# Spreading the choice of experts over sixteen slots, and loading gate columns inside wider tiles

## The diff under test

The choice of step s is divided over five slots: the two halves go to slots 11 and 15 of the step s - 2, the pairs, places and experts to slots 3, 7 and 9 of the step s - 1. Both halves for step 1 are done ahead of the loop. In block 2, the gate columns that stand beside tile 0's and tile 6's columns are loaded with them, so that those tiles are 8 and 6 columns wider. ScalarE copies them to the gate tile, which VectorE now zeroes ten slots earlier; tiles 2 and 8, which reuse the place of tiles 0 and 6, wait for those copies. The three separate loads are gone.

```diff
-        X2, Y2 = PROJ_SB + 7680, PROJ_SB + 10752
+        X2, Y2 = PROJ_SB + 7680, PROJ_SB + 10800
...
+        GATES_WITH = {0: 2 * ML_H, 6: FOX_H}
+
+        def loaded_2(t):
+
+            return view(X2 if t % 2 == 0 else Y2, KD, TILES_2[t][1] + GATES_WITH.get(t, 0))
+
         def tile_2(t):
-            at = X2 if t % 2 == 0 else Y2
-            return view(at, KD, TILES_2[t][1])
+            return loaded_2(t)[:, :, 0:TILES_2[t][1]]
...
         def load_w_2(sync, t):
             after(sync, in2_summed, t - 1)
+            if t in (2, 8):
+                sync.wait_ge(w_g_placed, 1 if t == 2 else 2)
...
-            sync.dma_start(tile_2(t), w_in_2[:, :, c0:c0 + n]).then_inc(w_2_loaded[t % 2], 16)
-
-        def load_w_g(sync):
-            sync.wait_ge(gates_zeroed, 1)
-            for c0, n, at in ((FF0, FOX_H, 0), (MF0, ML_H, MF), (MI0, ML_H, NG + MF)):
-                sync.dma_start(w_g_a[:, :, at:at + n], w_in_2[:, :, c0:c0 + n]).then_inc(w_g_loaded, 16)
+            sync.dma_start(loaded_2(t), w_in_2[:, :, c0:c0 + n + GATES_WITH.get(t, 0)]).then_inc(w_2_loaded[t % 2], 16)
+
+        def place_w_g(act, t):
+            n = TILES_2[t][1]
+            act.wait_ge(w_2_loaded[0], w_2_count(t))
+            act.wait_ge(gates_zeroed, 1)
+            for at, to, w in ((0, NG + MF, ML_H), (ML_H, MF, ML_H)) if t == 0 else ((0, 0, FOX_H),):
+                ins = nc.scalar.copy(w_g_a[:, :, to:to + w], loaded_2(t)[:, :, n + at:n + at + w])
+            ins.then_inc(w_g_placed, 1)
...
                 if t == 8:
-                    pe.wait_ge(w_g_loaded, 48)
+                    pe.wait_ge(w_g_placed, 2)
...
+            if slot == I0 + 7:
+                place_w_g(act, 0)
+            if slot == I0 + 6 * KD + 2:
+                place_w_g(act, 6)
...
-            if slot == I0 + 2 * KD:
+            if slot == I0 + 6:
                 dve.wait_ge(sc_summed, 2 * PH)
                 nc.vector.memset(w_g_a, 0.0).then_inc(gates_zeroed, 1)
...
                 for t in range(2, len(TILES_2)):
-                    if t == 5:
-                        load_w_g(sync)
                     load_w_2(sync, t)
...
+                CHOICE = ((-5, lambda s: choose_half(s, 0)), (-1, lambda s: choose_half(s, 1)), (3, choose_pairs),
+                          (7, choose_places), (9, choose_experts))
...
+                choose_half(1, 0)
+                choose_half(1, 1)
                 for i in range(STEPS + 1):
-                    s = i + AHEAD
...
-                        if s < STEPS:
-                            if j in (0, 2):
-                                choose_half(s, j // 2)
-                            if j == 4:
-                                choose_pairs(s)
-                            if j == 6:
-                                choose_places(s)
-                            if j == 8:
-                                choose_experts(s)
+                        for at, choose in CHOICE:
+                            if (i * PK + j - at) % PK == 0 and 1 <= (s := (i * PK + j - at) // PK + 1) < STEPS:
+                                choose(s)
```

More of the change, by code:

```diff
@@ L1518, in program @@
         OUT_ROW = [*range(KFOX), *range(KFOX + KML, KD), *range(KFOX, KFOX + KML)]
+        GATES_WITH = {0: 2 * ML_H, 6: FOX_H}
+        def loaded_2(t):
+            return view(X2 if t % 2 == 0 else Y2, KD, TILES_2[t][1] + GATES_WITH.get(t, 0))
         def tile_2(t):
-            at = X2 if t % 2 == 0 else Y2
-            return view(at, KD, TILES_2[t][1])
+            return loaded_2(t)[:, :, 0:TILES_2[t][1]]
         w_g_a, w_mq_a = view(Q_T, KD, 2 * NG), view(X2, KD, ML_W)
-        w_g_loaded = sem("w_g_loaded")
+        w_g_placed = sem("w_g_placed")
         w_out_a = [view(X2, 3, D), view(Y2, 3, D), view(W_Q, 2, D)]
```

## What the kernel has to compute

```python
sc = jnp.einsum('thcd,chnd->thcn', q, sub_keys)          # two halves c, 128 keys each
top_s, top_i = lax.top_k(sc, k)                          # k = 16, per half
cand_s = top_s[:, :, 0, :, None] + top_s[:, :, 1, None, :]
cand_i = top_i[:, :, 0, :, None] * PEER_N_KEYS + top_i[:, :, 1, None, :]
best_s, best_pos = lax.top_k(cand_s.reshape(TOKEN_BLOCK, PEER_HEADS, k * k), k)
idx = jnp.take_along_axis(cand_i.reshape(...), best_pos, axis=-1)
g = jax.nn.softmax(best_s, axis=-1)
pre = jnp.einsum('td,thkd->thk', xt, u[idx])
coef = g * jax.nn.gelu(pre, approximate=False)
return jnp.einsum('thk,thkd->td', coef, v[idx])
...
proj = hn @ w_in                                         # block 2
fq, fk, fv, ff, mq, mk, mv, mi, mf, mo, bq, bk, bv = jnp.split(proj, idx, axis=-1)
```

## Where the time went without the edit

| what | value |
|---|---|
| runs (us) | 2606.64, 2595.35, 2606.78; median 2606.64 |
| profiled execution (us) | 2598.01, span 2596.2 |
| busy | PE 81%, VectorE 67%, GpSimd 40%, ScalarE 23% of the span |
| gathers (software queue) | 536.94 MB, 54.5% of 16 DMA engines over the span |
| other loads (hardware queue) | 138.13 MB, 16.0% |

### One profiled run, no edit

One profiled execution on the slowest core, in us unless ns is written; L12 is line 12 of the kernel. 1 busy time (PEld: TensorE's weight loads), 2 busy tenths in 40 slices (PEclk: granted clock), 3 DMA queues, 4 the chain that ended last, 5 costly groups with the idle time before them and its releaser, 6 DMA issues. The chain is left out here.

```text
span 2596.2 us, 25381 instructions
## 1 busy us (share of the span) xinstructions
PE 2093.9 (81%) x7625; PEld 1323.4 (51%) x7625; DVE 1729.6 (67%) x3556; ACT 605.9 (23%) x1394; POOL 1036.9 (40%) x1083
## 2 busy tenths in 40 slices
PE   4985856887776977687887977877877799799999
PEld 4963544444332433343543433333337764688887
DVE  4856437987777876777676788778747462544565
ACT  2134312442222221112211232322221230211121
POOL 0000014656666776766775666666740000000000
PEclk8995887989887989888998988888988887899999
DMA  5741037999899999999999999999984300333222
GB/s 174 276 171 65 17 122 255 361 338 369 324 350 384 378 378 399 404 399 386 385 397 352 403 401 365 353 365 369 373 283 152 106 1 0 113 97 97 81 82 97
DMA packets 266857, 676.48 MB, mean 261 GB/s; under 512 B 25725, under 2 KB 114162, under 8 KB 266738
## 3 DMA queue, kind: packets, MB, share of 16 engines
q0 software_dynamic: 147456, 536.94, 54.5%
q1 hardware_dynamic: 119282, 138.13, 16.0%
HBM read 672.87 MB, written 2.10 MB: 260 GB/s over the span
## 5 line engine op out<-in xcount | busy, mean ns | idle before, releaser
L2189 PE MATMUL bank<-arena 128*128 128x512 f32 x1536 | 813.1, 663 | 161.9 <-DMA arena<-in_peer_v,arena 80.8
L2419 DVE SCALAR_TENSOR_TENSOR arena<-arena,h_ps 128x1024 f32<-128x1024 f32 x512 | 613.2, 1217 | 166.5 <-DMA arena<-in_peer_u,arena 113.8
L2152 POOL DMA_INDIRECT arena<-in_peer_v,arena x512 | 507.0, 990 | 337.6 <-issue 130.4
L2152 POOL DMA_INDIRECT arena<-in_peer_u,arena x512 | 514.6, 1005 | 224.4 <-issue 148.2
L2189 PEld LDWEIGHTS bank<-arena 128*128 128x128 f32 x1536 | 303.8, 211 | 515.5 <-issue 372.8
L2432 DVE SCALAR_TENSOR_TENSOR x<-arena,x 128x1024 f32<-128x1024 f32 x128 | 164.5, 1285 | 47.7 <-DMA arena<-in_peer_v,arena 27.8
L2273 ACT ACTIVATE arena<-ident,arena 128x128 f32<-128x128 f32 x384 | 136.1, 393 | 65.3 <-PE bank L2189 37.3
L142 DVE CAST parts<-arena 128x2048 fp32r<-128x2048 f32 (+4 forms) x60 | 68.1, 1136 | 114.9 <-DMA arena<-in_w_gate_up 73.1
L1453 PE MATMUL bank<-hT,arena 128*128 128x256 f32 x512 | 122.2, 394 | 19.3 <-DMA arena<-in_peer_w_q 17.2
L144 DVE TENSOR_TENSOR parts<-arena,parts 128x2048 fp32r<-128x2048 f32 (+4 forms) x60 | 126.7, 2111 | 4.5
L1453 PEld LDWEIGHTS bank<-hT,arena 128*128 128x128 f32 x512 | 101.4, 199 | 47.0 <-DMA arena<-in_peer_w_q 17.8
(11 more groups left out here) (413 smaller groups left out, 3426.4 us busy)
## 6 DMA issues: line engine op xcount, KB each, us to landing
arena<-in_w_in SPq DMA_DIRECT2D x16, 1536.0 KB, 6.6
arena<-in_w_ada SPq DMA_DIRECT2D x12, 2048.0 KB, 10.0
arena<-in_w_gate_up SPq DMA_DIRECT2D x44, 512.0 KB, 5.0
arena<-in_peer_w_q SPq DMA_DIRECT2D x16, 1024.0 KB
arena<-in_w_down SPq DMA_DIRECT2D x22, 512.0 KB, 3.5
arena<-in_peer_u,arena POOLq DMA_INDIRECT x512
arena<-in_peer_v,arena POOLq DMA_INDIRECT x512
arena<-in_w_in SPq DMA_DIRECT2D x8, 1024.0 KB
```

Source lines behind the costliest of these rows:

```text
L2152: nc.gpsimd.indirect_dma_start(out=ring[:, n % R, :], out_offset=None, in_=a[table][0], in_offset=bass.IndirectOffsetOnAxis(ap=expert[:, s ...
L2189: ins = nc.tensor.matmul(psum[half][:, :], diag[:, m % R, :], v_ring[:, n % R, half * 512:(half + 1) * 512], start=(s % PH == 0 and j == 0 ...
L2419: nc.vector.scalar_tensor_tensor(out=u_ring[:, n % R, :], in0=u_ring[:, n % R, :], scalar=1.0, in1=h_ps[:, :], op0=ALU.mult, op1=ALU.mult, ...
```

## A guess before measuring

The prediction took the gathers of expert rows to bound the kernel where the change acts. From 2606.64 us it took 6 for the gate columns and 8 for the choice, giving 2592.6; it predicted 2592 us, 2574 to 2605 in 8 of 10 cases.

## On the chip

The kernel now needs 0.52% more time.

| | median (us) | ratio to before | 95% interval |
|---|---|---|---|
| before | 2597.26 | 1 | |
| the change | 2614.25 | 1.0052 | 1.0035 to 1.0069 |

The change made the kernel slower by half a per cent, about 13.5 us (0.0052 x 2597.26). The medians are over all runs and the ratio leaves out disturbed ones, so the two differ a little. The profiled execution of after took 2616.42 us.

What follows compares the result with a forecast made beforehand.

Steps and rivals of the forecast that it cites:

- That the gathers bound the loop, and only a stretch in which they run empty costs: Where the change acts: gathers of expert rows fill the DMA engines at 400 GB/s; only stretches running empty cost time.
- The gate columns, counted as 6 us gained: Block 2's three small loads ahead of TensorE's next tile: removing them gains 5 us, plus 1 us for a slower recovery.
- The choice, counted as 8 us gained in the attention's steps: Some nine steps with block 1's attention: choosing earlier saves 8 us of 44 us lost as gathers fall to 204 GB/s.
- a fifth of the gaps: Steps with block 1's attention: about a fifth of 9 x 4.9 = 44 us would be regained, so 8 us.
- the sum: Whole kernel: 2606.64 us less 6 for the gate columns and 8 for the choice, 2592.6 us.
- The strongest rival in the prediction: Attention steps: VectorE's stalls leave the choice no gain, its earlier score wait eats gate gain; about 2602 us, no separate chance.

## Review

### Why the prediction was wrong

**The main cause of the slower time** is that two pieces of the choice came to stand directly ahead of the copies of block 1's attention keys in VectorE's program (the loop over the experts has 32 steps of 16 slots). VectorE works in program order, and TensorE waits for each key copy (two in a step, in slots 3 and 11) before it goes on to the expert values. The pairs (3.2 us) moved from slot 4, behind the copy, to slot 3, ahead of it; the next head's first half (1.8 us) moved to slot 11. Over the 16 key copies, VectorE's busy time between a slot's product and the end of its key copy grew from 15.5 to 55.4 us. Where nothing else delayed the copy, TensorE's idle time ahead of it grew by about these pieces: from 3.11 to 6.41 us in slot 3 of step 1 with the pairs alone moved, and from 4.51 to 6.92 us in slot 11 of step 2 in the whole change. Moving the pairs from slot 4 to slot 3 in the kernel before, and nothing else, took it to 1.0074 of its time (1.0044 to 1.0105), about as slow as the whole change (1.0052, 1.0035 to 1.0069). Putting the choice behind the attention's work within the same slots brought the change back to 1.0015, moving just the two pieces one slot on to 1.0012, and keeping the old places only while the attention runs made it faster than before, 0.9957 (0.9930 to 0.9984). What the half in slot 11 costs without the pairs wasn't run.

**That the gathers bound the loop, and only a stretch in which they run empty costs: right.** In step 2 of the changed kernel a TensorE that had idled 6.92 us (4.51 before) for the key copy in slot 11 was late with the values; GpSimd waited 4.00 us for a free place in the ring of `v` tiles, and the gathers fell to 12 GB/s for two microseconds where the kernel before had 373. A delay of TensorE thus reaches the gathers, although TensorE isn't the bound.

**The gate columns, counted as 6 us gained: the mechanism right, the size not settled.** The 17.5 us stop of TensorE ahead of block 2's tile 5 is gone, and the gathers no longer fall to 189 GB/s there; they stay at 399 GB/s or more. With this part alone the kernel took 0.9986 of the time (0.9965 to 1.0007), about 3.6 us less (0.0014 x 2597.26) and at most 9. So it isn't shown that the small ScalarE copies and the earlier zeroing cost anything.

**The choice, counted as 8 us gained in the attention's steps: wrong, and this is the step that failed.** The prediction said that "with the halves done a step ahead and the pairs one slot earlier" a fifth of the gaps would close. Alone, the spread choice took 1.0084 of the time (1.0053 to 1.0114), about 22 us more (0.0084 x 2597.26). The prediction looked at who waits for the choice (ScalarE's softmax) and not at who waits for the VectorE work that now comes after it. The trace of before had shown both: in step 5 the key copy at 647.43 us ended an idle time of TensorE of 9.08 us (most of it VectorE's own standstill), just ahead of the pairs. An earlier slot for the pairs was taken as a gain; it is the loss. Apart from this, the sum started from 2606.64 us, the median of three runs; over 42 runs it is 2597.26 us.

**A long idle time of TensorE costs more than itself.** In step 2, after idling 5.09 us ahead of the key copy in slot 3 instead of 2.26, TensorE took 3.60 us for four value products instead of 1.94, at a granted clock of 0.50 (1.2 GHz) instead of 1.00; from the start of the transposes to the end of these products it is 5.9 us against 3.1 (502.48 to 508.34, and 494.30 to 497.41). The Trainium skill, in "TensorE: Matmul & The Clock Gate", Part 1, says that the lower clock is the default and that activity releases it. The trace agrees: 1.00 after 2.26 us of idling, 0.50 after 5.09. The change didn't bring this in: in the same step of the kernel before the clock fell to 0.50 as well, after 4.51 us of idling. Most of those 5.09 us aren't the pairs' either; VectorE stood still for 3.95 us of them after the pairs were done. How much of the 22 us is the clock's wasn't measured by itself.

**The strongest rival in the prediction fell too.** It had VectorE wait for the last scores, because the gate tile is zeroed ten slots sooner, and the choice give back nothing, for about 2602 us. The step with that wait, step 18, took 50.8 us with the gate part alone and 48.1 before, far from the size of the loss, that kernel isn't slower, and the choice didn't just give back nothing: it cost.

**What stays open.** With the order turned round, or the two pieces moved, the change still stood at 1.0015 (0.9986 to 1.0043) and 1.0012 (0.9980 to 1.0043), above the kernel that keeps the old places during the attention, 0.9957 (0.9930 to 0.9984); the first interval lies just clear of the last, the second touches it. So something of the spreading probably still costs when the key copies come first. Where it costs isn't shown. At the slot 11 copies of steps 1 to 3 TensorE still idled 5.9 us with the order turned round and 5.1 us with the pieces moved, against 4.5 in the kernel before. But in the single profiled executions most of the difference lies behind step 9, when block 1's attention is over: 1081.3 and 1078.3 us there against 1065.7, and 453.5 and 462.9 up to it against 457.6. (Turning the order round also put the choice behind block 2's work there.) The halves ahead of the loop and the pieces in slots 7, 9 and 15 weren't tried by themselves. Nor is it settled whether the spread choice in the later steps gains by itself: 0.9957 with it and 0.9986 without overlap.

### What to carry to other kernels

When work moves to another slot of an engine that runs in program order, list what then comes after it in that slot and who waits for that; a piece of 3.2 us moved by one slot cost 0.74% here. Within a slot, put first what another engine waits for, and work with slack last. Spread work only over the steps whose slots are free of such waits: the same spreading cost 0.84% over all steps (without the gate part), and no cost was seen where it was kept to the steps beyond the attention's.

### What the runs showed of the hardware

- Three narrow loads of 16, 16 and 24 KB held SyncE's queue for 23.60 us, one of them for 13.0 us, while the DMA engines moved 397 GB/s, mostly gathers. The page counts 266857 DMA packets before and 263737 after: 3,120 packets fewer, for the same 676.48 MB.
- VectorE stands still for 0.6 to 6.4 us in the changed kernel (up to 8.6 with the gate part alone) ahead of some small attention instructions, with a releaser that the profile calls only "remote" (3.95 us ahead of the key copy of step 2 in the changed kernel). This happens with either order of the choice, at changing places. In that step what VectorE waits for is TensorE's own signal: the program has the copy at L1235, which came first, wait for products at L1222 alone; the profile draws them as ended at 495.24, and the signal came at 501.49. Why it comes so late wasn't found.
